# Gate projections with one 512-column and one 256-column matmul per input tile

**Trace summary.** The page is one execution under the profiler, slowest core; times in us unless marked ns, Lnnn a source line. Parts: engine busy times, 40 slices in busy tenths (PEclk is TensorE's granted clock), DMA queues, the critical chain, the costliest instruction groups (busy, mean ns, idle before and its releaser), DMA issues.

```text
span 346.7 us, 5621 instructions; the slowest of 8 cores (344.5 to 347.0 us)
## 1 busy us (share of the span) xinstructions
PE 329.7 (95%) x2227; PEld 305.0 (88%) x2227; DVE 230.5 (66%) x315; ACT 183.6 (53%) x328; POOL 66.9 (19%) x64
## 2 busy tenths in 40 slices
PE   6589999999999999999999999999999999999990
PEld 4368999889999999999999999999988888888890
DVE  3897794996956775765575877876866474555312
ACT  4755882846543655554645466765454464444212
POOL 2650477000000300222064512000000020020300
PEclk9969999999999999999999999999999999999997
DMA  6959646358475593463336433756777857655044
GB/s 166 313 169 316 209 152 192 99 174 275 157 242 176 146 276 127 144 207 138 118 129 181 129 116 133 232 163 213 238 228 213 229 175 244 227 150 170 0 121 121
DMA packets 19770, 62.46 MB, mean 180 GB/s; under 512 B 2720, under 2 KB 3488, under 8 KB 19616
## 3 DMA queue, kind: packets, MB, share of 16 engines
q1 hardware_dynamic: 19744, 62.10, 57.4%
HBM read 60.00 MB, written 2.10 MB: 179 GB/s over the span
## 4 chain that ended last, share of the span: by engine, by line
PE 89%; issue 3%; DVE 2%; DMA 2%; SPq 1%; ACT 1%; ACTq 0%; POOLq 0%; POOL 0%; DVEq 0%
PE ps L1043 28%; PE ps L1044 27%; PE ps L1045 27%; DMA raw<-in_weights 2%; DVE act_l L745 1%; PE ps L1175 1%; PE ps L1186 1%; PE ps L1188 1%; PE ps L1174 1%; PE ps L1149 1%; DVE wl L740 1%; PE ps L1208 1%; DVE wl L946 0%; SPq L357 0%; SPq L356 0%
## 5 line engine op out<-in xcount | busy, mean ns | idle before, releaser
L740 DVE TENSOR_TENSOR wl<-raw,wh 128x1024 fp32r<-128x1024 f32 x84 | 109.8, 1311 | 57.4 <-ACT wh L488 57.1
L488 ACT ACTIVATE wh<-raw 128x1024 fp32r<-128x1024 f32 (+1 forms) x88 | 90.7, 1040 | 81.0 <-PE ps L1045 42.0
L1043 PE MATMUL ps<-act_h,wl 128*128 128x256 f32 (+1 forms) x384 | 110.1, 287 | 0.0
L1045 PE MATMUL ps<-act_l,wh 128*128 128x256 f32 (+1 forms) x384 | 109.3, 285 | 0.0
L1044 PE MATMUL ps<-act_h,wh 128*128 128x256 f32 (+1 forms) x384 | 109.3, 285 | 0.0
L1043 PEld LDWEIGHTS ps<-act_h,wl 128*128 128x128 f32 x384 | 73.3, 191 | 0.2
L1044 PEld LDWEIGHTS ps<-act_h,wh 128*128 128x128 f32 x384 | 73.3, 191 | 0.0
L1045 PEld LDWEIGHTS ps<-act_l,wh 128*128 128x128 f32 x384 | 73.2, 191 | 0.0
L1043 PE MATMUL ps<-wh,act_l 128*128 128x512 f32 (+1 forms) x112 | 40.4, 361 | 7.3 <-DVE act_l L745 4.3
L1044 PE MATMUL ps<-wh,act_h 128*128 128x512 f32 (+1 forms) x112 | 39.6, 354 | 0.0
L1045 PE MATMUL ps<-wl,act_h 128*128 128x512 f32 (+1 forms) x112 | 39.5, 353 | 0.0
(11 more groups left out here) (145 smaller groups left out, 492.6 us busy)
## 6 DMA issues: line engine op xcount, KB each, us to landing
raw<-in_weights SPq DMA_DIRECT2D x100, 512.0 KB, 4.3
h<-in_x_own SPq DMA_DIRECT2D x4, 512.0 KB, 6.4
out<-h SPq DMA_DIRECT2D x8, 256.0 KB, 3.9
xt<-in_x_t SPq DMA_DIRECT2D x6, 256.0 KB, 6.6
raw<-in_weights SPq DMA_DIRECT2D x4, 256.0 KB, 4.7
halo_t<-in_x_halo_t SPq DMA_DIRECT2D x4, 256.0 KB, 5.6
fg<-in_fgain SPq DMA_DIRECT2D x1, 1024.0 KB, 8.1
xt<-in_x_t SPq DMA_DIRECT2D x4, 128.0 KB, 5.2
```

The source lines that it names most:

```text
L488: return nc.scalar.activation(dst, src, ACT.Copy, scale=scale)
L740: tt(split_slot(n, wl, xw_l), raw[:, n % RAW_RING, :], split_slot(n, wh, xw_h).bitcast(F32), ALU.subtract).then_inc(w_low, 1)
L1043: mm(out_ap, x_l, y_h, start=first, stop=False)
L1045: return mm(out_ap, x_h, y_l, start=False, stop=last)
```

**Starting point.**

| what | value |
|---|---|
| median of 3 runs | 349.28 us |
| profiled execution: its span, slowest core | 346.7 us |
| TensorE matmuls (PE) busy | 329.7 us (95%), x2227 |
| TensorE weight loads (PEld) busy | 305.0 us (88%), x2227 |
| VectorE (DVE) busy | 230.5 us (66%), x315 |
| ScalarE (ACT) busy | 183.6 us (53%), x328 |
| GpSimd (POOL) busy | 66.9 us (19%), x64 |
| HBM traffic over the span | 179 GB/s |
| gates by the trace | evictions from 90.2 to 137.2 us and from 203.6 to 251.3 us |

**Computes.**

```python
hn = rms_norm(h, norm_gain[i])
proj = hn @ w_in[i]                       # 2048 -> q, k, v, g_attn, u_pool, g_pool
q, k, v, g_attn, u_pool, g_pool = jnp.split(proj, splits, axis=-1)
a = swa_sink_attention(rope(q), rope(k), v, attn_sinks[i])     # 16 heads of 64
p = multiscale_pool(u_pool, pool_w[i], pool_scale[i])
mix = jnp.concatenate([a * jax.nn.silu(g_attn), p * jax.nn.silu(g_pool)], axis=-1)
h = h + mix @ w_out[i]
out = rms_norm(h, final_norm_gain)
```

**Change tried.** The high and low halves of the input now stand in one tensor, side by side for each input tile. For a gate, the weights' high half meets both of them in one matmul of 2 x 256 columns, which fills the whole PSUM bank; the weights' low half meets the high half in a matmul of 256 columns, into the bank's first half. The eviction adds the two halves of the bank with a reduce, and a second VectorE operation multiplies by 1/rms in place; a wait stands between the two. The tiles of u keep their three matmuls.

```diff
-        act_h = sb("act_h", [P, KT, COLS], F32R)
-        act_l = sb("act_l", [P, KT, COLS], F32R)
+        act = sb("act", [P, KT, 2, COLS], F32R)
+        act_h, act_l = act[:, :, 0, :], act[:, :, 1, :]
...
                 if kind == "u":
-                    dst, src, factor = u_buf[:, j % 2, :], ps[:, m % 2, 0:UCOLS], rstd_row[:]
+                    tt(u_buf[:, j % 2, :], ps[:, m % 2, 0:UCOLS], rstd_row[:], ALU.mult).then_inc(f_evac, 1)
                 else:
                     dst = mixed[:, j, :] if j < A_TILES else gate[:, j % 2, :]
-                    src, factor = ps[:, m % 2, 0:TOK], rstd_row[:, HIST:UCOLS]
-                tt(dst, src, factor, ALU.mult).then_inc(f_evac, 1)
+                    nc.vector.tensor_reduce(dst, ps[:, m % 2, :].rearrange("p (s c) -> p c s", s=2), AX_X, ALU.add
+                                            ).then_inc(g_halves, 1)
+                    dve.wait_ge(g_halves, j + 1)
+                    tt(dst, dst, rstd_row[:, HIST:UCOLS], ALU.mult).then_inc(f_evac, 1)
...
+            def gate_parts(bank, k, w_h, w_l):
+
+                mm(ps[:, bank, :], w_h, act[:, k, :, HALO:COLS], start=k == 0, stop=False)
+                return mm(ps[:, bank, 0:TOK], w_l, act_h[:, k, HALO:COLS], start=False, stop=k == KT - 1)
...
                     k = kn * i + kk
+                    if kind == "gate":
+                        last = gate_parts(m % 2, k, u_h[:, kk, :], u_l[:, kk, :])
+                        continue
                     last = parts(ps[:, m % 2, 0:COLS - cols.start], u_h[:, kk, :], u_l[:, kk, :], act_h[:, k, cols],
                                  act_l[:, k, cols], k == 0, k == KT - 1)
```

More of the change, by code:

```diff
@@ L287, in build @@
             sem("f_evac"), sem("u_sum"), sem("dif_ready"), sem("dif_hi"), sem("dif_lo"))
-        y_evac = sem("y_evac")
+        y_evac, g_halves = sem("y_evac"), sem("g_halves")
         s_done, s_chain, max_ready, exp_done, r_ready, p_norm = (
```

**Effect.** The kernel now needs 0.68% less time.

The time after is 347.06 us (median of 6 runs, 346.56 to 349.07), against 349.71 us (348.3 to 350.81) of the kernel before in as many runs. The ratio is 0.9932, with a 95% interval from 0.9908 to 0.9955: 2.4 us less, between 1.6 and 3.2. Some executions of any kernel run with cores at a lower granted clock and take longer, and ratios leave these out.

The account below looks back on a forecast made before the run. The prediction took TensorE to set the time where the change acts: 349.3 us, less 3.4 for 256 dropped matmuls at 13 ns, plus 0.2 of new waits, gave 346.1 us, between 344.6 and 349.0.

Parts of the forecast that it names:

- TensorE sets the time in the gates: Gate matmuls: TensorE has no idle time before any of them, and the chain of waits is PE for 89% of the span.
- Each matmul costs its columns plus some 13 ns, whatever its width: Matmul starts: 120 ns apart in gates, about 227 for 512 columns in the output projection; some 13 ns each beyond columns.
- The gain is 256 x 13 ns = 3.4 us: 16 gates of 16 input tiles: one matmul dropped per tile, 347 ns in place of 360, 3.4 us saved on the chain.
- The moving operand in two runs of 256 is free: Merged gate matmul: reading its moving operand as two runs of 256 elements was taken to cost nothing.
- VectorE's added 0.7 to 0.8 us per gate fit in, at perhaps 0.2 us of new waits: After each gate: a reduce of about 0.7 us plus a 0.42 us operation replace 0.42 us; perhaps 0.2 us of waits.
- the forecast of 84 to 92%: Gate stretches: VectorE, busy 71 to 79% before, was to go to about 84 to 92% and still have room.
- the feared case of 354 us: Gates: VectorE's queue delivers low halves late, PE waits some 0.5 us per gate, about 354 us; slower by over 1%: 0.08.
- 346.1 us in all: Whole kernel: 349.3 - 3.4 + 0.2 = 346.1 us; faster by over 1% 0.40, within 1% 0.52.

**Why the prediction was right in sign and size, and where its sum was off.**

The change took 2.4 us off the kernel (0.9932, 0.9908 to 0.9955), and 2.71 us (271.10 to 268.39) off the stretch from 55 us to VectorE's last residual addition of 512 columns, called the marked stretch here. **The cause is the dropped matmul.** In a gate TensorE never waits, so the distance between the starts of matmuls is the time. With three matmuls of 256 columns an input tile took 360 ns, with one of 512 and one of 256 it takes 346.7 or 353.3. When the merge alone was undone, with the new layout and VectorE's added work kept, the kernel was back at the time of before (ratio 1.0011, 0.9996 to 1.0025), and the stretch at 271.0 to 271.35 us.

Point by point:

- *TensorE sets the time in the gates.* Right: it was busy without a gap before, and is so after.
- *Each matmul costs its columns plus some 13 ns, whatever its width.* Right for 256 columns (120 ns) and 512 (227 ns), at the full clock. With each matmul of 512 columns in two blocks of the output projection parted into two of 256, these blocks took 46.08 us in place of 43.52, or 13.3 ns for each matmul added. "Whatever its width" is wrong. With the gates' input tiles as six matmuls of 128 columns each matmul took 112 ns, not 67, and the kernel 429.6 us; the trace of before already had matmuls of 144 columns 112 ns apart. At 272 columns what comes on top is 10 to 13 ns (123.3 to 126.7 ns).
- *The gain is 256 x 13 ns = 3.4 us.* This is the term that was mis-sized: the marked stretch shrank by 2.71 us. The sum took it for certain that 227 and 120 ns add up. The pair has two stable levels: in some parts of the gates it takes 346.7 ns, the sum of the two, in others 353.3 ns. Averaged over the gates an input tile takes 351.2 ns against 361.7, or 10.5 ns less: 2.7 us. Some 90 of 245 input tiles ran at the higher level, and 6.7 ns on that share of 256 is 0.6 of the missing 0.7 us. The trace of before had a sign of it: its u tiles, three matmuls of 272 columns, took 370 ns in some parts and 380 in others.
- *The moving operand in two runs of 256 is free.* Right: with the 512 columns as one run the kernel took 347.49 us, and the stretch was the same 268.4 us on five cores of eight; the other three had one wait each, of 0.1 to 1.0 us.
- *VectorE's added 0.7 to 0.8 us per gate fit in, at perhaps 0.2 us of new waits.* The work is as forecast: 0.68 and 0.42 us in place of 0.42. VectorE went from 71 and 79% busy to 89% in the two windows that the forecast of 84 to 92% was made for (82 and 95% on another core). The waits are none. With the old eviction put back the stretch stayed at 268.4 us on six cores, and was longer on two, where PE waited for ScalarE before the first gate. VectorE was busy 4.92 of 5.00 us from 218 to 223 us, but it was so before the change too. No weights came late in the gates. So the feared case of 354 us, with VectorE's queue making PE wait, did not come.
- *346.1 us in all.* From 349.3 us that was 0.9909; the measured 0.9932 has it just inside its interval. That it came so near is in part luck. The two errors, 0.7 us too much gain and 0.2 us of waits that were not there, partly cancel, and they make the forecast 0.5 us too low; the other 0.4 us to the measured 347.06 are the kernel before, whose median rose from 349.28 us in 3 runs to 349.71 in 6.

Which level an input tile has, 346.7 or 353.3 ns, depends on how the stream of matmuls ran before it, as far as the runs show. The gates are cut into eleven parts by other matmuls. A part keeps one level from its third tile to its end on every core, in the kernel with the change and in those with the old eviction and with the operand in one run. On six of the eight cores of the change the eleven levels are the same, with 353 ns in the first, fourth, sixth, ninth and tenth; in the last six parts they are the same on all cores of all three kernels. Where single cores depart, they do so in the first five, and on three of these five cores a wait of PE of 0.2 to 1.0 us before the first gate stands ahead of it. So it is not VectorE's work and not the form of the operand. Nor is it the data or the weight slots: after the same transposes at 96 us, core 5 ran at 353 ns for 8 us and core 1 at 347, in the same execution of the same program. And when the two matmuls of an input tile changed their order in the middle of an unbroken stream at the full clock, the level changed at 22 of 40 such places, while without a change of order it never did. Why there are two levels, and what in the chip sets the 6.7 ns between them, is open.

The Trainium skill ("TensorE: Matmul & The Clock Gate", section "Back-to-back issue gap") puts the distance of isolated warm matmuls at their columns at 2.4 GHz plus about 2.5 ns, and says that in a real stream of weight loads and matmuls both set the distance. The traces do not have the 2.5 ns: the fixed part is 13 ns here at 256 and 512 columns, with float32r operands and a weight load for each matmul. Whether the weight load makes the difference no run here shows. By that page's 2.5 ns, 256 dropped matmuls would be worth 0.6 us, an estimate; 2.7 were measured.

**What to carry to other kernels.**

Where TensorE is the bound and has no gaps, read what a matmul costs from the distance between starts in the timeline and not from its duration (283 ns for a distance of 120): what two widths cost beyond their columns is what joining two matmuls can give. Take these costs only for widths that the timeline shows: 13 ns on top of 256 and 512 columns did not hold at 128. Price a sequence with a margin, since the same matmuls can run at more than one level. More work on an engine off the chain can be free even where it goes from 76 to 90% busy, as VectorE did from 226 to 240 us; and a window that is full after the change may have been as full before it. And when a saving falls short of its sum, undo each side alone before blaming the engine that got more work.

**What the runs showed of the hardware that was not expected.**

- A float32r matmul of 128 columns has its next start 112 ns later, one of 256 columns 120 ns, one of 512 columns 227 ns, each with a weight load of its own, at the full clock. Halving a matmul from 256 to 128 columns saves 8 ns. Matmuls of 144 columns start 112 ns apart as well, and those of 272 columns 124.4 ns on average.
- The pair of 512 and 256 columns runs at 346.7 or at 353.3 ns, and keeps its level until the stream is interrupted or the order of the two is turned; three matmuls of 256 columns ran at 360 ns throughout, three of 272 at 370 or 380.
- The marked stretch of 268.4 us agreed within 0.2 us over all eight cores and, but for single waits, over the three kernels with merged matmuls, while whole times of one kernel spread over 2.5 us: a mark to mark distance resolves what the time does not.
